# Four gate tiles of the merge moved between the last products of the recurrent core, and a slab split moved into VectorE's wait for the spread norm

## The edit

The tiles 0 to 3 of the first branch's gates are computed by `exact_gate` at four places: inside the last `close_tile`, after `advance(1, 0)`, after the products with the sample states, and after `advance(1, 2)`. ScalarE writes their sigmoids to four buffers (`held_gates`) until the branch tiles are there. The four branch tiles of the first branch slab follow the head sums directly, gate tiles 4 and 5 are computed exactly (before: split) and stand between the head sums of the squares and the spread. So one slab less per layer is split (in the list `SPLIT`, 57 is left out), and the first split slab of the merge (59) is split by VectorE between its reciprocal and its use of the spread norm.

```diff
@@ -355,6 +355,7 @@
         zT, oR = blk(4, NSM), blk(4, NSM)
+        held_gates = [blk(T) for _ in range(3)] + [sq[:, 7, :]]
         chain_bank = {}
...
@@ -383,7 +384,7 @@
 
-        SPLIT = [NSLAB * L_ + n for L_ in range(DEPTH) for n in range(NSLAB) if n < 51 or n >= 57 and n != 58]
+        SPLIT = [NSLAB * L_ + n for L_ in range(DEPTH) for n in range(NSLAB) if n < 51 or n >= 59]
 
...
@@ -1035,6 +1036,15 @@
 
+                def exact_gate(t):
+
+                    if t % 2 == 0:
+                        held.append(slab())
+                    dense(held[-1], DC, 256, t % 2, h, "A")
+                    last().then_inc(*pe.up("bankA_full"))
+                    if t % 2:
+                        mark_free(1)
+
                 def close_tile(i):
...
@@ -1044,6 +1054,8 @@
                         last().then_inc(*pe.up(f"bank{kind}_full"))
+                    if i:
+                        exact_gate(0)
                     eng.wait_ge(*pe.after("tatu_a"))
...
@@ -1127,6 +1139,7 @@
                 advance(1, 0)
+                exact_gate(1)
                 eng.wait_ge(*pe.after("g_ready"))
...
@@ -1146,12 +1159,14 @@
                 last().then_inc(*pe.up("bankA_full"))
+                exact_gate(2)
                 eng.wait_ge(*pe.after("hs_ready"))
...
                 advance(1, 2)
+                exact_gate(3)
                 eng.wait_ge(*pe.after("zt_ready"))
...
@@ -1190,13 +1205,6 @@
 
-                def exact_gates():
-                    s = slab()
-                    for j in range(2):
-                        dense(s, DC, 256, j, h, "A")
-                        last().then_inc(*pe.up("bankA_full"))
-                    mark_free(1)
-
                 def gates():
...
@@ -1208,19 +1216,17 @@
 
-                exact_gates()
+                exact_branch(slab(), 0, 4)
+                mark_free(1)
                 eng.wait_ge(*pe.after("o_squares"))
                 sum_heads("V", gnsq)
-                exact_gates()
+                exact_gate(4)
+                exact_gate(5)
                 eng.wait_ge(*pe.after("o_inverse"))
                 spread_heads(gnsq[:, 4, :])
-                exact_branch(slab(), 0, 4)
-                mark_free(1)
-                eng.wait_ge(*pe.after("h_split"))
-                gates()
-                mark_free(1, True)
                 s = slab()
                 exact_branch(s, 0, 2)
+                eng.wait_ge(*pe.after("h_split"))
                 gates()
...
@@ -1288,7 +1294,7 @@
                     m_ = state["split"]
-                    if m_ == len(SPLIT) or (SPLIT[m_] % NSLAB == 57 and not state["merging"]):
+                    if m_ == len(SPLIT) or (SPLIT[m_] % NSLAB == 59 and not state["merging"]):
                         return
...
@@ -1585,11 +1591,17 @@
 
+                def held_gate(t):
+                    a(held_gates[t], take()[:, 0:T], ACT.Sigmoid).then_inc(*ac.up("bankA_free"))
+                    ac.mark("held_gate")
+
                 def close_tile(i):
...
                     ac.mark("tatu_a")
+                    if i:
+                        held_gate(0)
                     a(oa[:, :, P * i:P * (i + 1)], chunk4(take()), ACT.Copy).then_inc(*ac.up("bankA_free"))
...
@@ -1609,6 +1621,7 @@
                 advance(4)
+                held_gate(1)
                 a(xs2[0:NSM, :], take()[0:NSM, 0:256], ACT.Copy).then_inc(*ac.up("bankA_free"))
...
@@ -1617,10 +1630,12 @@
                 ac.mark("or_ready")
+                held_gate(2)
                 eng.wait_ge(*ac.after("hs_made"))
...
                 advance(6)
+                held_gate(3)
                 advance(7)
...
@@ -1649,17 +1664,14 @@
                 eng.wait_ge(*ac.next("small_out", 48))
-                first_gates(0, 2)
                 eng.wait_ge(*ac.after("o_var"))
...
                 state["merging"] = True
+                eng.wait_ge(*ac.next("state_out", 16))
                 split(1)
-                first_gates(2, 4)
-                eng.wait_ge(*ac.next("state_out", 16))
+                first_gates(4, 6)
                 split(2)
-                first_gates(4, 6)
-                split(1)
                 first_gates(6, 8)
...
@@ -2297,14 +2309,25 @@
                 ve.mark("h_split")
+                eng.wait_ge(*ve.next("small_out", 48))
+
+                def held_branch(lo, hi):
+                    for t in range(lo, hi):
+                        eng.wait_ge(*ve.after("held_gate"))
+                        tt(sq[:, t, :], take()[:, 0:T], held_gates[t], ALU.mult).then_inc(*ve.up("bankV_free"))
+
+                held_branch(0, 2)
                 eng.wait_ge(*ve.after("branch_rounded"))
...
                 ve.mark("oc_split")
+                held_branch(2, 4)
                 ts(gnsq[:, 4, :], take()[:, 0:T], 1.0 / HD, GN_EPS, ALU.mult, ALU.add).then_inc(*ve.up("bankV_free"))
...
                 ve.mark("o_inverse")
+                state["merging"] = True
+                split(1)
                 for i in range(4):
...
@@ -2313,18 +2336,14 @@
                 ve.mark("oa_ready")
-                state["merging"] = True
-                split(1)
 
...
 
-                first_branch(0, 4)
+                first_branch(4, 6)
                 split(2)
-                first_branch(4, 6)
-                split(1)
                 first_branch(6, 8)
...
                 eng.wait_ge(*ve.after("branch_rounded"))
```

## The program it belongs to

```python
# A: RWKV-7 time mixing, 8 heads x 64
def step(S, inp):
    r_t, w_t, k_t, v_t, a_t, b_t = inp
    sa = jnp.einsum('bhij,bhj->bhi', S, a_t)
    S = S * w_t[:, :, None, :] + sa[..., :, None] * b_t[..., None, :] + v_t[..., :, None] * k_t[..., None, :]
    return S, jnp.einsum('bhij,bhj->bhi', S, r_t)
...
mean = jnp.mean(o, axis=-1, keepdims=True)
var = jnp.mean(jnp.square(o - mean), axis=-1, keepdims=True)
on = ((o - mean) * lax.rsqrt(var + GN_EPS)).reshape(B, T, A_DIM) * lp['rwkv_lnx_w'] + lp['rwkv_lnx_b']
out = (on + bonus.reshape(B, T, A_DIM)) * g
...
gates = jax.nn.sigmoid(u_g).reshape(B, T, N_BRANCH, D_MODEL)
merged = (gates[:, :, 0] * (o_a @ lp['w_pa']) + gates[:, :, 1] * (o_b @ lp['w_pb'])
          + gates[:, :, 2] * (o_c @ lp['w_pc']))
x = x + merged @ lp['w_out']
```

## Baseline

| | before |
|---|---|
| median of 3 runs | 2281.55 us (2281.27 to 2283.4) |
| profiled execution, its own time | 2280.24 us |
| its span | 2278.6 us |
| TensorE busy | 2151.6 us (94% of the span) |
| VectorE busy | 1384.7 us (61%) |
| ScalarE busy | 811.0 us (36%) |
| mean granted TensorE clock | 0.958 of full |
| chain that ended last | PE 76%, DVE 10%, SP's queue 7%, ACT 3% |

### One profiled run, no edit

How to read it: one execution, slowest core, us unless ns; L and a number is a source line. 1 busy time by engine, 2 the same in 40 slices (tenths; PEclk the granted TensorE clock), 3 DMA queues, 4 the chain that set the end, 5 groups by cost and what they waited for, 6 DMA issues and landing times.

```text
span 2278.6 us, 38075 instructions
## 1 busy us (share of the span) xinstructions
PE 2151.6 (94%) x15048; PEld 1867.0 (82%) x15048; DVE 1384.7 (61%) x2196; ACT 811.0 (36%) x1157; POOL 241.5 (11%) x412
## 2 busy tenths in 40 slices
PE   7999988789999999999999999878899999999998
PEld 7999985235687899999999999844357878999998
DVE  5665578684543556765666655777753434576645
ACT  4333533224220334333543344332332213453333
POOL 1000003543100000000010000045440000000000
PEclk9999999899995999999999999989999959999999
DMA  6445433466400343545445454335663003444452
GB/s 260 174 166 176 168 127 103 116 201 190 164 9 15 129 165 134 184 167 184 152 161 189 173 177 167 111 98 151 178 213 114 20 22 129 167 167 167 167 185 77
DMA packets 118308, 331.31 MB, mean 145 GB/s; under 512 B 18225, under 2 KB 75698, under 8 KB 88050
## 3 DMA queue, kind: packets, MB, share of 16 engines
q1 hardware_dynamic: 97314, 282.11, 35.9%
q0 software_dynamic: 17248, 41.69, 6.0%
q10 hardware_dynamic: 3568, 5.07, 0.6%
HBM read 323.73 MB, written 5.07 MB: 144 GB/s over the span
## 4 chain that ended last, share of the span: by engine, by line
PE 76%; DVE 10%; SPq 7%; ACT 3%; issue 2%; DMA 1%; ACTq 0%; DVEq 0%
PE bank L520 75%; SPq L420 3%; DVE ring_r L1750 2%; SPq L391 2%; SPq L402 2%; ACT arena_r L1297 2%; PE bank L523 1%; DVE tmp L1869 1%; DVE arena L2174 1%; DVE rstd L1781 1%; DMA arena<-in_k 0%; DVE arena L2284 0%; DVE h L1794 0%; DVE h_r L1755 0%; DMA arena<-in_ki 0%
## 5 line engine op out<-in xcount | busy, mean ns | idle before, releaser
L520 PE MATMUL bank<-arena_r 128*128 128x288 f32 x3984 | 984.6, 297 | 2.9 <-DVE h_r L1755 1.3
L520 PE MATMUL bank<-arena_r,ring_r 128*128 128x288 f32 x2960 | 873.6, 295 | 0.0
L520 PEld LDWEIGHTS bank<-arena_r 128*128 128x128 f32 x3984 | 694.0, 189 | 8.8 <-DVE h_r L1755 5.1
L1750 DVE TENSOR_TENSOR ring_r<-ring,arena_r 128x2048 fp32r<-128x2048 f32 x216 | 489.7, 2288 | 230.7 <-ACT arena_r L1297 230.0
L520 PEld LDWEIGHTS bank<-arena_r,ring_r 128*128 128x128 f32 x2960 | 556.4, 188 | 0.0
L1297 ACT ACTIVATE arena_r<-ring 128x2048 fp32r<-128x2048 f32 x216 | 410.9, 1908 | 286.6 <-PE bank L520 269.5
L520 PE MATMUL bank<-h_r,arena_r 128*128 128x288 f32 (+1 forms) x1296 | 384.5, 297 | 0.0
L520 PE MATMUL bank<-arena 128*128 128x128 f32 (+15 forms) x2344 | 313.4, 329 | 58.3 <-DMA arena<-in_ki 29.7
L520 PEld LDWEIGHTS bank<-arena 128*128 128x128 f32 (+8 forms) x2344 | 225.7, 188 | 131.9 <-issue 49.9
L520 PE MATMUL bank<-tmp_r,arena_r 128*128 128x288 f32 x896 | 265.1, 296 | 0.0
L520 PEld LDWEIGHTS bank<-h_r,arena_r 128*128 128x128 f32 (+1 forms) x1296 | 244.5, 189 | 0.9
(11 more groups left out here) (302 smaller groups left out, 2099.9 us busy)
## 6 DMA issues: line engine op xcount, KB each, us to landing
ring<-in_w SPq DMA_DIRECT2D x230, 1024.0 KB, 4.9
ring<-in_v SPq DMA_DIRECT2D x128, 128.0 KB, 2.9
ring<-in_v POOLq DMA_DIRECT2D x128, 128.0 KB, 3.1
ring<-in_k SPq DMA_DIRECT2D x80, 128.0 KB, 3.5
ring<-in_k POOLq DMA_DIRECT2D x80, 128.0 KB, 3.5
arena<-in_k SPq DMA_DIRECT2D x48, 128.0 KB, 3.7
arena<-in_k POOLq DMA_DIRECT2D x48, 128.0 KB, 3.6
arena<-in_ki POOLq DMA_DIRECT2D x128, 32.0 KB, 2.0
```

Of the source, the lines that this page charges most:

```text
L520: state["last"] = nc.tensor.matmul(out, lhsT, rhs, start=start, stop=stop, skip_group_check=True)
L1750: tt(as_r(w_), w_, as_r(slab_r[:, m_ % ROUNDED, :]).bitcast(F32), ALU.subtract).then_inc(*ve.up("dve_step"))
```

## Expected

TensorE was taken to bound the kernel in core and merge, at half clock late in the core. Tail 15 us shorter and core 5 us longer make a layer 10 us shorter, the whole 20: 2262 us, range 2244 to 2279.

## Timing with the edit

The edit hardly moved the run time (-0.49%).

| | before | after |
|---|---|---|
| median (5 runs each on one chip) | 2281.27 us (2280.46 to 2283.4) | 2269.28 us (2268.6 to 2271.42) |
| ratio, 95% interval | | 0.9951 (0.9938 to 0.9965) |
| span of the profiled execution | 2278.6 us | 2268.2 us |
| mean granted TensorE clock | 0.958 | 0.962 |

The kernel became 12 us faster, 0.5%. 2262 us was forecast, with a range of 2244 to 2279 us.

What follows compares the result with a forecast made beforehand.

Steps and rivals of the forecast that it cites:

- the core's limit: Core's last part: TensorE hardly waits; its 58 us are long because the granted clock is 0.50 from about 690 to 744 us.
- the 6 us forecast: Gate tiles in the core: three of a layer's four take 6 us each, the other 4 us.
- What a tile costs in the end: Core: four gate tiles add 22 us and give back about 17 us, so the core gets 5 us longer per layer.
- The forecast of 17: Core: about 17 us given back per layer, each tile leaving the clock up about 5 us for 10 us of half-clock work.
- The tail: Behind the core: shorter by 15 us per layer.
- The two exact slabs removed: Behind the core: two exact gate slabs go, 7.92 us each, 15.8 us.
- the 1.6 us for a slab used exactly in place of split: Behind the core: making gate tiles 4 and 5 exact adds 2 x (3.96 - 3.18) = 1.6 us.
- The third term: Behind the core: a wait of 0.7 us before the first branch tile goes too.
- the waits for the root and the reciprocal: Behind the core: the branch tiles and the two exact tiles still cover the root and the reciprocal.
- The sum: Whole kernel: core 5 us longer, a layer 10 us shorter, the whole 20 us shorter.
- The strongest rival: Core: single tiles don't lift the clock, cost 28 us a layer against 15 saved; about 2307 us. Slower by over 0.2%: 0.09.

## Review

### Why the prediction was right, and which of its terms were too large

**Main cause of the outcome.** The core's last part is here the stretch from the transposes at its head (at 680 us in layer 0) to the first head sum of the group norm, 61 us before the change. Moving four gate tiles (float32 products of 128x288, 4 us a tile) out of the stretch behind the recurrent core makes that stretch 14 us shorter in each layer, and placed one by one among the core's short products they lengthen the core by only 5.75 us in layer 0 and 9.57 us in layer 1, less than the 19.2 and 19.4 us that they take there. The difference is mainly TensorE's clock. Of its waits in the core one of 0.9 us went, and the others (0.78, 1.6, 1.1 and 0.6 us) are as before. With the same four tiles in one block at the head of the core's last part the kernel took 2278.2 us against 2269.3, and the clock behind the block stayed at 0.50 from 710 to 752 us; with the tiles spread it stood at 1.00 again from 702 to 708 and from 719 to 735 us. With the tiles behind the core it took 2282.6 us, beside 2280.1 for the kernel before. The gain is therefore neither the new order behind the core nor work taken away: it comes from where the four tiles stand.

**The clock was read rightly as the core's limit.** The prediction said that TensorE hardly waits in the core, that the core is long because of its half clock, and that a tile would keep or bring back full clock. The short products show what that is worth. These are the same 64 records of the core's last carried products on TensorE's timeline, before (clock at 0.50) and after (1.00), 3.62 and 2.06 us, in layer 0:

```profile
725.03 3.62 PE L520 MATMUL bank<-gate,tmp 64*64 64x32 f32 x64
```

```profile
732.76 2.06 PE L521 MATMUL bank<-gate,tmp 64*64 64x32 f32 x64
```

The clock rose during the second and third tile, which took 5.27 and 5.74 us against the 6 us forecast.

**What a tile costs in the end** was forecast at 5 us for four, and here the sizes were off. The tiles took 19.2 us where 22 were forecast, and gave back 13.5 us in layer 0 and 9.8 in layer 1 where 17 were forecast. The two misses point opposite ways, and so layer 0's 5.75 us came close to the forecast of 5 partly by luck; layer 1 took 9.57 us. The forecast of 17 also stood on a loose sum. It gave each tile 5 us of full clock that do the work of 10 us at half; that is 5 us given back by a tile, and 20 us by four. Behind the second tile the clock stayed up for 4 us in both layers.

Two rows split the core's last part into three in each layer: the first 64x64 products behind the last inverse, and the 128x128 products behind which the last chunk's state is made, where the fourth tile has just ended. Before, layer 0 and then layer 1:

```profile
695.62 1.12 PE L520 MATMUL bank<-tmp,arena 64*64 64x64 f32 x16
...
716.59 1.91 PE L520 MATMUL bank<-cst,arena 128*32 128x128 f32 x8
...
1822.11 1.12 PE L520 MATMUL bank<-tmp,arena 64*64 64x64 f32 x16
...
1843.07 1.91 PE L520 MATMUL bank<-cst,arena 128*32 128x128 f32 x8
```

After:

```profile
698.04 1.12 PE L521 MATMUL bank<-tmp,arena 64*64 64x64 f32 x16
...
728.17 1.06 PE L521 MATMUL bank<-cst,arena 128*32 128x128 f32 x8
...
1820.84 1.12 PE L521 MATMUL bank<-tmp,arena 64*64 64x64 f32 x16
...
1851.07 1.06 PE L521 MATMUL bank<-cst,arena 128*32 128x128 f32 x8
```

| given back (us): length before, less length after without the tiles | layer 0 | layer 1 |
|---|---|---|
| up to the first row, with the first tile | 1.4 | 0.3 |
| from there to the second row, with the second, third and fourth tile | 6.0 | 6.1 |
| from there to the head sums, behind the fourth tile | 6.0 | 3.4 |

The first tile gave back least, although it also fills a wait of 0.9 us ahead of the core's next products, which is not the clock's doing. In layer 0 it put the fall of the clock off, from 9.0 to 14.5 us behind the transposes at the head of this part; in layer 1 it did not. The stretches in which the clock fell, before and then after, in layer 1, are both about 12 us behind the transposes (1807.38 and 1802.40 us):

```profile
1819.00:1820.00 1.00, 1.00 (x7) 1.00 (x7) 0.93 (x4) 0.00 (x0) 0.00 (x0) 0.58 0.02 8
```

```profile
1814.00:1815.00 1.00, 1.00 (x16) 1.00 (x16) 0.94 (x3) 0.00 (x0) 0.62 (x1) 0.58 0.00 0
```

Full clock is also worth little there. In the kernel before it lasted 2.8 us longer in layer 1's part than in layer 0's, and the part was only 0.56 us shorter (14.73 against 15.29 us), 0.2 us for a microsecond.

Most of what layer 1 gave back less was lost behind the fourth tile. There the clock stayed up for 7.4 us in layer 0 (to 735.5 us) and for 4.1 us in layer 1, where it fell here:

```profile
1855.00:1856.00 1.00, 1.00 (x13) 0.94 (x11) 0.20 (x1) 0.14 (x1) 0.00 (x0) 0.56 0.28 115
```

So in layer 1 the 64 records shown above took 3.63 us, as before the change. In this stretch a microsecond at full clock gave back 0.8 us (6.0 of 7.4, 3.4 of 4.1), where the forecast counted a full one.

**The tail**, from the first head sum to VectorE's first product of the second branch, was forecast 15 us shorter, and was 14.3 and 13.8 us shorter. The two exact slabs removed (15.8 us) and the 1.6 us for a slab used exactly in place of split were right, and sum to 14.2. The third term was wrong: the wait of 0.7 us for the spread norm did not go. TensorE still waits for VectorE's first use of that norm, 0.68 us, since its next product needs a bank that this use frees. That the waits for the root and the reciprocal stay covered was right; for the first split slab this needs VectorE's early split, without which TensorE waited 2.5 us for the slab in each layer and the kernel took 4.9 us more.

**The sum.** 10 us a layer were forecast; measured were 8.5 us in layer 0 and 4.2 us in layer 1, and 2.3 us were lost outside both stretches. What took these 2.3 us was not tested. Of the parts outside, the one between the layers was 3.7 us longer than before (1012.1 against 1008.4 us). With VectorE's early split moved back, which leaves this part's code as it is, it took 1009.6 us, so its length differs by 2.5 us between executions without a change of its code. The direction came out as forecast, and the time of 2269.3 us lies within the range; the gain is 12 us where 20 were forecast.

**The other side.** The strongest rival was that single tiles don't lift the clock, with 2307 us. It fell: at half clock a tile would have taken 8 us, and none took over 5.82. With the four tiles left out of TensorE's work the kernel took 2253.1 us, so that they cost 2.0 us each net; a rival with the clock up in any case, and 4 us a tile, would have had it at 2237.

### What to carry to other kernels

Where the profile shows TensorE busy but its granted clock at half, long products moved in among the short ones cost less than their own duration: here 2 us for a tile of 4 us. Here it paid to spread them: in one block the same four tiles made the core 6.7 us longer in layer 0 and 3.3 us longer in layer 1. The second and third tile started 4.5 and 7.0 us after the clock had fallen; other distances were not tested. Look also at what stands behind a tile, since full clock gave back 0.8 us a microsecond behind the fourth tile and 0.2 us in the part behind the first. Ask of moved work what it had covered in its old place: one split slab that came too late took back 5 of the 12 us gained.

### What the runs showed of the hardware

A busy TensorE can sit at half clock. In the run with the tiles in one block it was busy for 39.16 us of the 42 us from 710 to 752 at a granted clock of 0.50, with products of 32 or 64 rows, or of few columns, for the most part; before the change it was back at 1.00 2.7 us after the wide float32 products of 128 rows had begun. The Trainium skill, page "TensorE: Matmul & The Clock Gate", section "What's actually happening", has the clock set by how busy TensorE has been lately and gives an idle engine as the case of 1.2 GHz. Its two levels agree with this trace; idleness as the only case of the lower one does not, since the trace has the engine busy at 0.50, and here the measurement decides.

When the clock changes differs with equal instructions. In the kernel before, the fall came 9.0 us behind the transposes in layer 0 and about 12 us in layer 1. In layer 1 of the changed kernel it also came about 12 us behind them, and with VectorE's split moved back, which leaves the core's instructions as they are, 15 us. Among the short products the clock came up by itself for 3 us in layer 0 of the run with the four tiles left out, and from 717 to 720 us in the run with the tiles behind the core. The same section says that the point of the change varies between runs of one kernel; no two traces here are of one kernel, but those of equal core instructions agree with it.

Such differences are a plausible part of the spread of the kernel before, 2275.65 to 2284.03 us over 23 runs: the two runs with the lowest mean clock, 0.954, both took 2284.03 us, and the one with the highest, 0.960, took 2275.65 us, though one at 0.956 took 2275.98 us. That was not tested by itself.
